# Rows of two experts gathered in one pass of 256 columns

**Profiler page.** The page is one execution under the profiler, slowest core; times in us unless marked ns, Lnnn a source line. Parts: engine busy times, 40 slices in busy tenths (PEclk is TensorE's granted clock), DMA queues, the critical chain, the costliest instruction groups (busy, mean ns, idle before and its releaser), DMA issues.

```text
span 2232.9 us, 28638 instructions
## 1 busy us (share of the span) xinstructions
PE 2154.5 (96%) x10639; PEld 1799.3 (81%) x10639; DVE 1452.9 (65%) x1533; ACT 1212.3 (54%) x1507; POOL 41.5 (2%) x75
## 2 busy tenths in 40 slices
PE   9999998879999999999899997999999999989999
PEld 8888876668888887888788786888788899878887
DVE  5655456548898889889645566545554579585544
ACT  4444456447777777777544474444444466554443
POOL 1000001000000000000000010000000000000000
PEclk9999998989999999999999999999999999999999
DMA  8455433228898889889555551555455435414551
GB/s 283 180 177 183 171 128 113 76 83 345 329 356 338 335 328 353 339 337 356 206 189 183 177 176 69 173 188 186 171 188 189 169 134 189 151 39 170 188 188 57
DMA packets 64665, 457.06 MB, mean 205 GB/s; under 512 B 7410, under 2 KB 7903, under 8 KB 10175
## 3 DMA queue, kind: packets, MB, share of 16 engines
q1 hardware_dynamic: 63760, 455.24, 55.4%
q0 software_dynamic: 384, 0.46, 0.2%
q10 hardware_dynamic: 430, 0.15, 0.0%
HBM read 454.77 MB, written 1.05 MB: 204 GB/s over the span
## 4 chain that ended last, share of the span: by engine, by line
issue 79%; PE 16%; DVE 2%; POOL 1%; DVEq 1%; ACT 1%; POOLq 0%; ACTq 0%
PE gu L1618 2%; PE gu L1616 2%; PE gu L1617 2%; PE acc L1616 2%; PE acc L1618 2%; PE acc L1617 2%; PE acc L1691 1%; PE acc L1693 1%; PE acc L1692 1%; POOL qk_rstd L562 1%; DVE wlo L982 0%; DVEq L1397 0%; POOL n_rstd L488 0%; DVE aux L1426 0%; DVE big L1398 0%
## 5 line engine op out<-in xcount | busy, mean ns | idle before, releaser
L982 DVE TENSOR_TENSOR wlo<-raw,whi 128x2048 fp32r<-128x2048 f32 x437 | 1000.7, 2291 | 456.0 <-ACT whi L572 454.4
L572 ACT ACTIVATE whi<-raw 128x2048 fp32r<-128x2048 f32 x437 | 836.1, 1913 | 263.0 <-PE acc L1618 214.2
L1616 PE MATMUL gu<-whi,actA_hi 128*128 128x512 f32 x1472 | 584.5, 397 | 2.2 <-DVE actA_lo L994 1.3
L1618 PE MATMUL gu<-whi,actA_lo 128*128 128x512 f32 x1472 | 573.7, 390 | 0.0
L1617 PE MATMUL gu<-wlo,actA_hi 128*128 128x512 f32 x1472 | 572.3, 389 | 0.0
L1618 PEld LDWEIGHTS gu<-whi,actA_lo 128*128 128x128 f32 x1472 | 276.3, 188 | 59.0
L1616 PEld LDWEIGHTS gu<-whi,actA_hi 128*128 128x128 f32 x1472 | 276.5, 188 | 57.1 <-issue 3.4
L1617 PEld LDWEIGHTS gu<-wlo,actA_hi 128*128 128x128 f32 x1472 | 276.9, 188 | 53.5
L1616 PE MATMUL acc<-whi,hT_hi 128*128 128x512 f32 x656 | 257.1, 392 | 2.2 <-DVE hT_lo L1218 2.2
L1618 PE MATMUL acc<-whi,hT_lo 128*128 128x512 f32 x656 | 256.4, 391 | 0.0
L1617 PE MATMUL acc<-wlo,hT_hi 128*128 128x512 f32 x656 | 255.9, 390 | 0.0
(11 more groups left out here) (321 smaller groups left out, 2259.7 us busy)
## 6 DMA issues: line engine op xcount, KB each, us to landing
raw<-in_slabs SPq DMA_DIRECT2D x425, 1024.0 KB, 4.8
raw<-in_slabs SPq DMA_DIRECT2D x4, 704.0 KB, 4.1
raw<-in_slabs SPq DMA_DIRECT2D x3, 768.0 KB, 4.2
raw<-in_slabs SPq DMA_DIRECT2D x4, 512.0 KB, 3.7
x<-in_x SPq DMA_DIRECT2D x2, 512.0 KB, 3.7
out<-x SPq DMA_DIRECT2D x2, 512.0 KB, 2.8
raw<-in_slabs SPq DMA_DIRECT2D x1, 128.0 KB, 2.2
aux<-in_mla_q_norm POOLq DMA_DIRECT2D x1, 96.0 KB, 6.7
```

The source lines that it names most:

```text
L572: act.activation(whi[:, n0 % SPLIT], raw[:, n0 % RAW], ACT.Copy).then_inc(slab_hi, 1)
L982: dve.tensor_tensor(wlo[:, n0 % SPLIT], raw[:, n0 % RAW], whi[:, n0 % SPLIT].bitcast(F32), ALU.subtract).then_inc(slab_split, 1)
L1616: pe.matmul(o, xh, wh, start=start, stop=False)
L1618: return pe.matmul(o, xl, wh, start=False, stop=stop)
```

**Old kernel.**

| | before |
|---|---|
| time, median of 3 runs | 2228.61 us (2226.83 to 2243.48) |
| time of the profiled execution / its span | 2234.65 us / 2232.9 us |
| PE busy / DVE busy / ACT busy over the span | 96% / 65% / 54% |
| DMA traffic over the span | 205 GB/s |

**Computes.**

```python
def moe_swiglu(h, router, w_gate, w_up, w_down):
    ...
    probs = jax.nn.softmax((ht @ router).astype(jnp.float32), axis=-1)
    vals, idx = lax.top_k(probs, TOP_K)          # TOP_K = 2 of N_EXPERTS = 8
    wts = vals / jnp.sum(vals, axis=-1, keepdims=True)
    gates = jnp.einsum('tk,tke->te', wts, jax.nn.one_hot(idx, N_EXPERTS, ...))
    for e in range(N_EXPERTS):
        out = out + gates[:, e:e + 1] * swiglu(ht, w_gate[e], w_up[e], w_down[e])   # inner width 2048
```

**Patch.** One gather fetches the rows of experts 2q and 2q + 1 side by side: `pick` becomes 256 columns wide (an even and an odd half for each of the two token tiles), and each product writes 256 columns. The two banks hold four of the eight blocks of features at that width, so a gather runs in two bursts of 16 products, in the odd expert behind slabs 10 and 17; the second waits until the first has been read. In front of the first expert the second burst goes to the other two banks of `acc`. ScalarE copies the even half, scaled, into `xg_hi[0]`, and the odd half, scaled, as float32 into a new buffer `xg_odd`; VectorE makes `xg_lo[0]` from the even half. In the even expert, at slab 12, ScalarE rounds `xg_odd` into `xg_hi[1]`, and at slab 13 VectorE subtracts for `xg_lo[1]`. The transposes of `pick` (for the scatter) go one step earlier.

```diff
@@ -49,7 +49,8 @@
 TAPS = 4
-OPERAND_AT = 15
+GATHER_AT = (10, 17)
+ODD_AT = 12
 WIDTHS = {"conv_in": [2048] * 12, "out": [2048] * 4, "mla_down": [1408] * 4, "mla_up": [1536] * 3 + [1024] * 4,
@@ -333,13 +334,15 @@
         yg_hi, yg_lo = [big_r[:, D * n:D * n + D] for n in range(2)]
-        pick = hT_hi[:, 2 * P:4 * P]
+        pick = [v[:, 2 * P:4 * P] for v in (hT_hi, hT_lo)]
+        xg_odd = area(3072, D)
         put = big_r[:, 2 * D:2 * D + NT * P]
...
         yg_hi_done = sem("yg_hi_done")
+        odd_hi_done, odd_lo_done = sem("odd_hi_done"), sem("odd_lo_done")
         iota_i = area(8832, P).bitcast(I32)
@@ -426,15 +429,18 @@
-            def body(ex, first, last, parity):
+            def body(ex, first, last, pair):
                 for k in range(0 if first else 2, 3 * (F_EXPERT // FC) + (0 if last else 2)):
-                    fn(k, ex, first, last, parity)
-
-            body(0, True, False, 0)
+                    fn(k, ex, first, last, pair)
+
+            body(0, True, False, (0, 0))
             with e.Fori(0, EXPERTS // 2 - 1) as i:
-                body(2 * i + 1, False, False, 1)
-                body(2 * i + 2, False, False, 0)
-            body(EXPERTS - 1, False, True, 1)
+                body(2 * i + 1, False, False, (1, i))
+                body(2 * i + 2, False, False, (0, i + 1))
+            body(EXPERTS - 1, False, True, (1, EXPERTS // 2 - 1))
+
+        def in_pair(kt, odd, base=2):
+            return (slice(None), base + (kt % 4) // 2, slice((2 * (kt % 2) + odd) * P, (2 * (kt % 2) + odd + 1) * P))
@@ -647,20 +653,25 @@
-                def operand(e, kt, parity):
-
-                    if kt == 0:
-                        act.wait_ge(gathered, e + 1)
-                    r = act.activation(xg_hi[parity][:, kt * P:(kt + 1) * P],
-                                       acc[:, 2 + kt // 4, (kt % 4) * P:(kt % 4 + 1) * P], ACT.Copy, scale=col(v, g0 + kt))
-                    if kt % 4 == 3:
+                def operand(q, kt, odd, base=2):
+
+                    if kt % 4 == 0 and not odd:
+                        act.wait_ge(gathered, 2 * q + kt // 4 + 1)
+                    o = xg_odd if odd else xg_hi[0]
+                    r = act.activation(o[:, kt * P:(kt + 1) * P], acc[in_pair(kt, odd, base)], ACT.Copy, scale=col(v, g0 + kt))
+                    if kt % 2 and odd:
                         r.then_inc(xg_hi_done, 1)
+                def odd_operand():
+
+                    act.drain()
+                    act.activation(xg_hi[1], xg_odd, ACT.Copy).then_inc(odd_hi_done, 1)
+
                 def result(e):
...
-                def at(k, ex, first, last, parity):
+                def at(k, ex, first, last, pair):
                     kind, c = ffn_kind(f, k, ex)
@@ -673,15 +684,21 @@
                         bank = tp[:, (f.u0 + t) % 2]
-                        if t == 3:
+                        if t == 2:
                             act.activation(put, bank[:, 2 * P:4 * P], ACT.Copy)
                         act.activation(hT_hi[:, 0:2 * P], bank[:, 0:2 * P], ACT.Copy).then_inc(tp_hi, 1)
-                    if not last and OPERAND_AT <= k < OPERAND_AT + KT // 2:
-                        for j in range(2):
-                            operand(ex + 1, 2 * (k - OPERAND_AT) + j, 1 - parity)
+                    odd, q = pair
+                    if odd and not last:
+                        for n in range(2):
+                            if GATHER_AT[n] < k <= GATHER_AT[n] + 4:
+                                for j in range(2):
+                                    operand(q + 1, 4 * n + k - GATHER_AT[n] - 1, j)
+                    if not odd and k == ODD_AT:
+                        odd_operand()
                 for kt in range(KT):
-                    operand(0, kt, 0)
+                    for j in range(2):
+                        operand(0, kt, j, (2, 0)[kt // 4])
                 each_expert(act, at)
@@ -1172,23 +1189,29 @@
-                def choose(e):
+                def choose(q):
                     for t in range(NT):
-                        r = dve.tensor_scalar(pick[:, t * P:(t + 1) * P], iota, slot_of[:, at_expert(t, e)], None, ALU.is_equal)
+                        for odd in range(2):
+                            r = dve.tensor_scalar(pick[t][:, odd * P:(odd + 1) * P], iota, slot_of[:, at_expert(t, 2 * q + odd)],
+                                                  None, ALU.is_equal)
                     r.then_inc(picked, 1)
...
-                def operand(e, kt, parity):
-                    if kt % 4 == 0:
-                        dve.wait_ge(xg_hi_done, 2 * e + kt // 4 + 1)
-                    r = dve.scalar_tensor_tensor(xg_lo[parity][:, kt * P:(kt + 1) * P],
-                                                 acc[:, 2 + kt // 4, (kt % 4) * P:(kt % 4 + 1) * P], col(v, g0 + kt),
-                                                 xg_hi[parity][:, kt * P:(kt + 1) * P].bitcast(F32), ALU.mult, ALU.subtract)
-                    if kt == KT - 1:
+                def operand(q, kt, base=2):
+                    if kt % 2 == 0:
+                        dve.wait_ge(xg_hi_done, 4 * q + kt // 2 + 1)
+                    r = dve.scalar_tensor_tensor(xg_lo[0][:, kt * P:(kt + 1) * P], acc[in_pair(kt, 0, base)], col(v, g0 + kt),
+                                                 xg_hi[0][:, kt * P:(kt + 1) * P].bitcast(F32), ALU.mult, ALU.subtract)
+                    if kt % 4 == 3:
                         r.then_inc(xg_lo_done, 1)
+
+                def odd_operand(q):
+
+                    dve.wait_ge(odd_hi_done, q + 1)
+                    dve.tensor_tensor(xg_lo[1], xg_odd, xg_hi[1].bitcast(F32), ALU.subtract).then_inc(odd_lo_done, 1)
@@ -1217,15 +1240,19 @@
                                           ALU.subtract).then_inc(tp_read, 1)
-                    if not last and k == 12:
-                        choose(ex + 1)
-                    if not last and OPERAND_AT + 2 <= k < OPERAND_AT + 2 + KT // 2:
-                        for j in range(2):
-                            operand(ex + 1, 2 * (k - OPERAND_AT - 2) + j, 1 - parity)
+                    odd, q = pair
+                    if odd and not last:
+                        if k == GATHER_AT[0] - 1:
+                            choose(q + 1)
+                        for n in range(2):
+                            if GATHER_AT[n] + 2 < k <= GATHER_AT[n] + 6:
+                                operand(q + 1, 4 * n + k - GATHER_AT[n] - 3)
+                    if not odd and k == ODD_AT + 1:
+                        odd_operand(q)
...
                 for kt in range(KT):
-                    operand(0, kt, 0)
+                    operand(0, kt, (2, 0)[kt // 4])
                 each_expert(dve, at)
@@ -1864,14 +1891,17 @@
-                def gather(e, n):
-
-                    pe.wait_ge(picked, n + 1)
-                    for kt in range(KT):
-                        o = acc[:, 2 + kt // 4, (kt % 4) * P:(kt % 4 + 1) * P]
+                def gather(q, n, base=2):
+
+                    if n == 0:
+                        pe.wait_ge(picked, q + 1)
+                    elif base == 2:
+                        pe.wait_ge(xg_lo_done, 2 * q + 1)
+                    for kt in range(4 * n, 4 * n + 4):
+                        o = acc[:, base + (kt % 4) // 2, 2 * (kt % 2) * P:2 * (kt % 2 + 1) * P]
                         for t in range(NT):
                             for part, rows in enumerate((rows_hi, rows_lo)):
-                                r = pe.matmul(o, rows[:, t, kt * P:(kt + 1) * P], pick[:, t * P:(t + 1) * P],
+                                r = pe.matmul(o, rows[:, t, kt * P:(kt + 1) * P], pick[t],
                                               start=t == 0 and part == 0, stop=t == 1 and part == 1)
@@ -1889,24 +1919,31 @@
-                def transposes(c, ex):
+                def transposes(c, ex, odd):
                     pe.wait_ge(gu_read, 2 * (f.c0 + c + 1) + 2 * C * ex)
...
                         r = pe.transpose(tp[:, (f.u0 + c) % 2, j * P:(j + 1) * P], h_tok[:, 0, j * P:(j + 1) * P], ident[:, :])
-                    if c == 3:
+                    if c == 2:
                         for t in range(NT):
                             r = pe.transpose(tp[:, (f.u0 + c) % 2, (2 + t) * P:(3 + t) * P],
-                                             pick[:, t * P:(t + 1) * P].bitcast(F32), ident[:, :])
+                                             pick[t][:, odd * P:(odd + 1) * P].bitcast(F32), ident[:, :])
                     r.then_inc(tp_full, 1)
-                def at(k, ex, first, last, parity):
+                def at(k, ex, first, last, pair):
                     kind, c = ffn_kind(f, k, ex)
+                    odd, q = pair
+                    parity = odd
                     if c == C:
-                        parity = 1 - parity
-                    if kind == "up_a" and c % C == 0:
-                        pe.wait_ge(xg_lo_done, ex + 1 + c // C)
```

(19 more changed lines are left out.)

**Forecast.** The prediction took TensorE to bound the experts' stage, with VectorE close behind at 89%. From 2228.6 us it took off 13.8 for fewer gathers and added 3 for stalls: 2218 us, range 2211 to 2227.

**Outcome.** New time over old: 1.006, so slower.

The changed kernel took 2247.03 us (median of 14 runs) against 2229.84 us (14 runs) of the kernel before; the ratio is 1.006, with a 95% interval of 1.0044 to 1.0075. So it is slower: the medians differ by 17 us, the ratio, estimated from the same runs, puts it at 0.6% or about 13 us, and 11 us less had been forecast.

What follows compares the result with a forecast made beforehand.

Steps and rivals of the forecast that it cites:

- TensorE sets the pace in the experts' stage: Experts' stage: TensorE busy 73.15 of one expert's 73.4 us, so work leaving its queue shortens the kernel if VectorE keeps up.
- Seven gathers of 3.52 us: Gathers inside the experts' stage: 24.6 us on TensorE become three of 3.6 us, 10.8 us, so 13.8 us less.
- a product of 256 columns: Wide gather on TensorE: estimated 0.113 us per product, half the 512-column step, as much as for 128 columns.
- The extra ScalarE copy and VectorE subtract for the odd experts: In even experts, four times: 0.96 us copy and 1.15 us subtract delay next slabs' split, 0.8 us stall each, 3 in all.
- The start of the stage: Before the first expert: ScalarE makes sixteen pieces instead of eight but begins after half the gather, so no cost.
- the weights did keep up: Weight loads in the experts' stage: must flow 2 to 5% faster than 340 GB/s, with no wait for them so far.
- within 1% of the one before: Whole kernel's time against the kernel before: a change of no more than 1% was given chance 0.94.
- The rival that was named: Experts' stage: all new work exposed, 4 x 2.1 us plus ScalarE's pieces, 26 us against 13.8 saved, about 2241 us.

**Why the prediction was wrong.**

**What was right.** TensorE sets the pace in the experts' stage, and the wide gather takes work from it: 3.52 us per expert became two bursts of 2.0 us for two experts. Seven gathers of 3.52 us (24.6 us) became three of 4.0 (12 us), 12.6 us less, where 13.8 had been forecast; a product of 256 columns took 0.126 us in the mean and not 0.113. The extra ScalarE copy and VectorE subtract for the odd experts had been put at 0.8 us of stall in each of four experts, 3 us in all; that came near, with 1.1 to 1.2 us, 4.6 us in all. The start of the stage cost nothing, as forecast: 7.1 us from the first gather product to the first expert product in both kernels. And the weights did keep up: with the bursts moved to two slabs earlier they flowed at 342 GB/s through the stage, against 335 before.

**The step that failed.** The prediction counted what the new ScalarE and VectorE work takes, and priced its delay of "the split of the next slabs" alone; a wait for the gathered rows themselves it put at nothing, without following when they are ready. VectorE makes the low part of an expert's rows in eight pieces of 128 columns, and in front of the first product of the next expert, which stands at slab 23, the program lets TensorE wait for the last of them. Before, VectorE made its last two pieces in its step of slab 20, and they were ready 2.8 us ahead of that product (995.87 against 998.68 us), as these two lines of the kernel before show:

```profile
995.26 0.61 DVE L1187 SCALAR_TENSOR_TENSOR actA_lo<-acc,vecs,actA_hi 128x128 fp32r<-128x128 f32 x2
998.68 0.47 PE L1616 MATMUL gu<-whi,actA_hi 128*128 128x512 f32 x1
```

The change splits the gather into bursts behind slabs 10 and 17 in place of one behind 14, and VectorE takes one piece per slab: the last piece of the even expert's rows falls in its step of slab 23 itself. In that step VectorE first splits slab 25, which must wait until TensorE has released the buffer of slab 22. So TensorE cannot begin slab 23 until work has run that starts only when it ends slab 22: ScalarE's 1.9 us, VectorE's 2.3 us, the piece of 0.34 us. At the wait that was followed up VectorE's own queue ended later still, by 0.4 us: the split of slab 24 and what follows it stood ahead of the split of slab 25. The weights of slab 23 lay ready all that time. By the code, the rows that slab 23 multiplies were ready too: its products read the first four of the eight pieces and those of slab 24 the other four, but the one wait in front of slab 23 asks for all eight. A wait for the first half alone would be another remedy; no run tried it.

**The main cause of the loss.** Three waits of 5.6 us, one for each pair gathered inside the stage, and behind each of them 12 or 13 products at half the granted clock, 2.5 to 2.7 us: 24.6 us in all, twice what the gather saved. By terms: 12.6 saved, 24.6 and 4.6 lost make 16.6 us slower; the stage measured 11.25 us more. Of the 5.4 us between, 1.2 lie in the last expert's stretch, where the kernel before ended at a lower granted clock (0.83 in its last 20 us, against 0.92); the rest is not followed up here. The cause itself is shown twice over. The change with its two bursts merely two slabs earlier, same instructions and same engine time, has none of these waits and slow products: its stage is 23.7 us shorter, all of it in the three stretches that had held the waits, and the kernel is 0.4% faster than before (ratio 0.9957, 0.9932 to 0.9983). And the kernel before with its narrow gather three slabs later, so that its last pieces too fall in slab 23, waits 6 us seven times and is 63 us slower in one run, 54 us in its stage. With the bursts one slab earlier the wait was 2.7 us. That the time stayed within 1% of the one before, as had been thought likely, is then no merit of the sum: a saving of 13 us and a loss of 25 us, which was not in it, happened to come out near nothing.

**The rival that was named** was the wrong one: it let all the added work of ScalarE and VectorE stand in TensorE's way, and came by chance near the measured time with 2241 us. These engines had the time. Their busy time in the stage is the same (522 and 430 us) in the slow schedule and in the fast one.

The clock's part was not in the prediction at all, since no wait of this length stood in the stage before; the longest there was 2.4 us. The granted clock was 1.00 (2.4 GHz) up to the wait and 0.50 (1.2 GHz) for the products behind it. The Trainium skill warns of this on its page "TensorE: Matmul & The Clock Gate", in the section "HAM oscillation — how this bites in real kernels": in its example TensorE waits about 3 to 5 us for a transfer in every round of a loop, and starts every round at the lower clock. The traces here agree after each of the three waits of 5.6 us in the changed kernel. With the bursts one slab earlier the waits were 2.7 us, shorter than the page's rule asks for, and the clock fell all the same, with a delay; there the measurement decides.

**What to carry to other kernels.**

When work is moved along a pipelined schedule, write down for every result the step in which its last piece is made and the step that waits for it, and keep steps between the two; and let a step wait for no more than it reads. In this kernel three steps (the kernel before) left 2.8 us to spare and two left 0.2 us; one step brought a wait of 2.7 us and none a wait of 5.5 us. An engine with idle time cannot help if the piece stands in its queue behind work that waits for the consumer itself. A saving in the bounding engine is easily eaten by one such wait per round, and a wait of TensorE must be priced with the slow products behind it: here 5.6 us of waiting cost about 8. Which slab a burst stands behind is a single constant, and is worth a sweep before the change is judged.

**What the runs showed of the hardware that had not been expected.**

Products of this float32 kind step by 0.11 us at 128 columns, 0.12 us at 256 and 0.23 us at 512: a product of 128 columns costs nearly as much as one of twice the width. This had been estimated from the other two widths; the step at 256 columns is now measured. What had not been expected is that the granted clock's fall does not need to come at once: after waits of 5.4 to 5.5 us the very first product was slow, and after waits of 2.7 us three to six products ran at full rate before seven or eight slow ones.
